# Reordered head and sample loop, four partition groups in the sample stage, partial-sum product a unit later, output weights in five loads

## The diff under test

1. **Head.** `const_ready` waits only for five loads on a semaphore of their own (`head_in`): the constants, `g_mem`, `wmem`, `g_mix`, `kn_mem`. The three first inputs (two memory tiles, the samples) have a buffer and a semaphore each. `W1` is loaded in five column chunks right behind them; the other small loads come later on `c_in`, the window copies last. TensorE does both memory tiles and the samples' transposes before it turns the keys.
2. **Sample loop.** Two update banks (5 and 7) and two buffers `Sbs`; the update of sample `b + 2` is made ahead; the fills stand before the loop and after samples 1 and 3.
3. **Sample stage.** The 8 samples are done as two groups of four, each sample of a group in its own 32 partitions of the same bank, product by product in turn. The values of samples 5 to 7 use the key buffers and are loaded when these are turned. The diagonal blocks are taken once for a group, and the rows are turned by TensorE straight from VectorE's result, with no way through memory. The mask `blk128` moves inside the table of constants.
4. **Gate stage.** The partial-sum product and `WEIGHTS` come one unit later.
5. **Output stage.** Five loads for `wout[:, 3:8]`; the first token tile goes over `k` outside and halves inside, and waits for each load by itself.

```diff
-            load(xt, mem_d[0:128, :], x_in)
-            load(cst[:, :], C_d[:, 0:c_early])
+            load(x_first[0], mem_d[0:128, :], first_in[0])
+            load(cst[:, :], C_d[:, 0:c_early], head_in)
+            load(g_mem[:, :], I["norm_mem_g"][0].rearrange("(p j) -> p j", j=KD), head_in)
+            load(wmem, I["w_mem_kv"][0].rearrange("(p j) n -> p j n", j=KD), head_in)
+            load(x_first[1], mem_d[128:256, :], first_in[1])
+            load(x_first[2][0:8, :], x_s, first_in[2])
...
+            for c in range(NCH):
+                load(W1[:, :, c * CH:c * CH + CH], W1_d[:, :, c * CH:c * CH + CH], w_chunk_in[c])
+            sp_e.wait_ge(xn_ready, 1)
+            load(xt, x_p[0:128, :], x_in)
...
-            dve.wait_ge(c_in, CIN[0])
-            V.tensor_scalar(qn_gain[:, 0:512], qn_gain[:, 0:512], 0.125, None, ALU.mult)
+            dve.wait_ge(head_in, 80)
...
+                    if i is None and h % 2 == 0:
+                        pe.wait_ge(w_chunk_in[c], 16)
...
+                    def update(b):
+                        MM(bank(5 + 2 * (b % 2))[:, 0:256], km8[:, b, :], P[0:8, GV:GV + 256], start=True, stop=True).then_inc(supd_done, 1)
+
+                    update(0)
+                    fill(3)
+                    pe.wait_ge(seT_ready, 1)
+                    update(1)
                     for b in range(NB):
-                        if b:
-                            pe.wait_ge(supd_used, b)
-                        MM(bank(5)[:, 0:256], km8[:, b, :], P[0:8, GV:GV + 256], start=True, stop=True).then_inc(supd_done, 1)
                         pe.wait_ge(sbd_ready, b + 1)
-                        last = MM(bank(6)[0:8, 0:256], qTm[:, b, :], Sb[:, :], start=(b == 0), stop=(b == NB - 1))
+                        last = MM(bank(6)[0:8, 0:256], qTm[:, b, :], Sbs[b % 2], start=(b == 0), stop=(b == NB - 1))
...
-                        if b < 3:
-                            fill(b + 3)
+                        if b + 2 < NB:
+                            update(b + 2)
+                        if b in (1, 3):
+                            fill(4 + b // 2)
...
                 if b >= NVR:
-                    pool.wait_ge(S3["AB_done"], b - NVR + 1)
-                gather(Vs[b % NVR], 1, b, vs_in[b % NVR])
+                    pool.wait_ge(S3["kt_tp"], NKT * (b + 1))
+                gather(Vs[b], 1, b, vs_in[b])
...
+                four = [(b, slice(32 * (b % 4), 32 * (b % 4) + 4)) for b in range(4 * g, 4 * g + 4)]
+                o = bank(5 + 2 * g)[:, 0:64]
...
                 for r in range(NSEL):
-                    MM(o, p(r), Vs[b % NVR][:, r, :], start=False, stop=False, skip_group_check=True)
+                    for b, at in four:
+                        MM(o[at, :], SC[:, 4 * b:4 * b + 4, r], Vs[b][:, r, :], start=False, stop=False, skip_group_check=True)
...
+            for g in range(2):
+                pe.wait_ge(S3["orow_ready"], g + 1)
+                for n in range(2):
+                    last = TR(bank((0, 3)[g])[:, 128 * n:128 * n + 128], orows[:, 2 * g + n, :, :].rearrange("p a b -> p (a b)"), ident)
+                last.then_inc(S3["samT_done"], 1)
...
-        LOGS, WEIGHTS = (18, 36, 54, 72), (20, 38, 56, 74)
+        LOGS, WEIGHTS = (18, 36, 54, 72), (21, 39, 57, 75)
...
-                if u - 1 in LOGS:
-                    i = LOGS.index(u - 1)
+                if u - 2 in LOGS:
+                    i = LOGS.index(u - 2)
...
-            sy.dma_start(wout[:, 3:8, :], wout_d[:, 3:8, :]).then_inc(S4["wout_in"], 16)
+            for k in range(3, KD):
+                sy.dma_start(wout[:, k, :], wout_d[:, k, :]).then_inc(wout_in[k - 3], 16)
```

More of the change, by code:

```diff
@@ L565, in tile @@
                     evacuate(nx, 128, (3, 4))
-            norm(2, NB)
             evacuate(None, NB, range(NCH))
@@ L586, in _, with norm @@
             chain(V.memset(one[:, :], 1.0))
-            dve.wait_ge(c_in, CIN[0])
-            V.tensor_scalar(qn_gain[:, 0:512], qn_gain[:, 0:512], 0.125, None, ALU.mult)
+            dve.wait_ge(head_in, 80)
             V.memset(Sa[:, :], 0.0).then_inc(const_ready, 1)
             dve.wait_ge(const_ready, 1)
-            def norm(k, R, gain):
+            def norm(k, R, gain, used=None):
+                x = x_first[k] if isinstance(k, int) and k < 3 else xt
                 dve.wait_ge(rstd_ready, k + 1)
                 wait_min(dve, xn_tp, k)
-                V.tensor_scalar(xn[0:R, :], xt[0:R, :], rstd[0:R, :], None, ALU.mult).then_inc(xn_ready, 1)
+                V.tensor_scalar(xn[0:R, :], x[0:R, :], rstd[0:R, :], None, ALU.mult).then_inc(xn_ready, 1)
                 dve.wait_ge(xn_tp, k + 1)
+                if used is not None:
+                    dve.wait_ge(kv_done, used)
                 V.tensor_tensor(hTs[:, :, 0:R], bank(0, 2).rearrange("p (j t) -> p j t", j=KD)[:, :, 0:R],
@@ L762, in _ @@
                 for j in range(KD):
-                    last = MM(bank(2), hTs[:, j, :], wmem[:, j, :], start=(j == 0), stop=(j == KD - 1))
+                    last = MM(bank(2 + u), hTs[:, j, :], wmem[:, j, :], start=(j == 0), stop=(j == KD - 1))
                 last.then_inc(kv_done, 1)
+            transposes(2, NB)
+            for u in range(2):
                 pe.wait_ge(mk_ready, u + 1)
                 for a in range(2):
-                    last = TR(bank(7)[:, a * 128:(a + 1) * 128], QN[:, a * 128:(a + 1) * 128], ident)
+                    last = TR(bank(7 - u)[:, a * 128:(a + 1) * 128], QN[:, 256 * u + a * 128:256 * u + (a + 1) * 128], ident)
                 last.then_inc(kv_tp, 1)
-                pe.wait_ge(kv_p, u + 1)
-            pe.wait_ge(w_in_s, 16)
             def project(i, R, *halves):
@@ L885, in tile @@
                     fill(8, 9)
-            transposes(2, NB)
             project(None, NB, *range(2 * NCH))
+            pe.wait_ge(c_in, CIN[0])
             tile(None, NB, ahead=True)
@@ L1393, in build @@
         Vs = [big(NSEL, 64) for _ in range(NVR)]
+        Vs += [Ks[b % NKR] for b in range(NVR, NB)]
         WV = [tt(NWIN, 64) for _ in range(NVR)]
@@ L1613, in _ @@
                 for r in range(2):
-                    last = MM(bank((6, 1, 0, 3)[b % 4])[0:4, 0:256], p(38 + r), MV[b % NVR][:, r, :],
-                              start=(r == 0), stop=(r == 1), skip_group_check=True)
+                    for b, at in four:
+                        last = MM(bank((6, 1)[g])[at, 0:256], SC[:, 4 * b:4 * b + 4, 38 + r], MV[b][:, r, :],
+                                  start=(r == 0), stop=(r == 1), skip_group_check=True)
                 last.then_inc(S3["AB_done"], 1)
-            pe.wait_ge(S3["samT_in"], 32)
@@ L2169, in build @@
         xm_out = [sem(f"xm_out{n}") for n in range(2)]
+        wout_in = [sem(f"w_out_in{n}") for n in range(KD - 3)]
         R_ = lambda t: 128 if t < NT else NB
@@ L2210, in project @@
                     pe.wait_ge(S4["x2_ready"], t - 1)
-                if not t:
-                    pe.wait_ge(S4["wout_in"], 16)
-                for half in range(2):
-                    for k in range(KD):
-                        last = MM(bank(2 * (t % 2) + half)[0:R, :], mT[:, k, C_(t)], wout[:, k, half * 512:half * 512 + 512],
-                                  start=(k == 0), stop=(k == KD - 1))
+                halves = [(half, k) for k in range(KD) for half in range(2)] if t == 0 else [(half, k) for half in range(2) for k in range(KD)]
+                for half, k in halves:
+                    if t == 0 and half == 0 and k >= 3:
+                        pe.wait_ge(wout_in[k - 3], 16)
+                    last = MM(bank(2 * (t % 2) + half)[0:R, :], mT[:, k, C_(t)], wout[:, k, half * 512:half * 512 + 512],
+                              start=(k == 0), stop=(k == KD - 1))
                 last.then_inc(S4["op_done"], 1)
```

208 lines of the change are left out of this document (108 added, 100 removed).

## What the kernel has to compute

```
bi   = rmsnorm(x) @ w_in                    # 1024 x 6556; the first 2460 columns feed the branches, 4096 are merge gates
A    stick-breaking attention (4 heads x 64); the samples attend to 4096 cached positions (cache_sb_k, cache_sb_v)
B    sparse attention (compressed / top-k selected / sliding window); the samples read cache_nsa_*
       o_b = g0 * p_c @ vcmp + g1 * p_s @ vs + g2 * p_w @ vw
C    gated linear attention: s_new = exp(log_a) * s + k v^T ;  o_c = q s_new      (samples: one step from state_gla)
M    cross-attention into 256 memory tokens: kv = rmsnorm(mem) @ w_mem_kv         (samples: cache_mem_k, cache_mem_v)
x   += (sum_i sigmoid(gate_i) * (branch_i @ w_branch_i)) @ w_out
x   += HMoE(rmsnorm(x))                     # top 2 of 4 experts inside the top 1 of 4 groups
```

## Where the time went without the edit

| | us |
|---|---|
| median of 3 runs | 2448.85 |
| lowest, highest | 2442.31, 2452.86 |
| the profiled execution | 2449.8 |
| its span from first to last instruction | 2447.8 |
| mean granted TensorE clock | 0.882 of full speed |
| TensorE busy | 2085.6 (85%) |
| VectorE busy | 859.5 (35%) |
| ScalarE busy | 531.4 (22%) |

### Profiler output for the unedited kernel

One profiled execution on the slowest core, in us unless ns is written; L12 is line 12 of the kernel. 1 busy time (PEld: TensorE's weight loads), 2 busy tenths in 40 slices (PEclk: granted clock), 3 DMA queues, 4 the chain that ended last, 5 costly groups with the idle time before them and its releaser, 6 DMA issues. The chain is left out here.

```text
span 2447.8 us, 26089 instructions
## 1 busy us (share of the span) xinstructions
PE 2085.6 (85%) x9964; PEld 1491.6 (61%) x9964; DVE 859.5 (35%) x1419; ACT 531.4 (22%) x1126; POOL 442.3 (18%) x548
## 2 busy tenths in 40 slices
PE   1868998997689888879869999999979948999992
PEld 0224554554556666679659778788854437777771
DVE  0032223323134465545256655662211141111113
ACT  1102222222056544422021221212100000111110
POOL 0000000000026442010011332331100004333323
PEclk8878999898589888965889999999989969999996
DMA  7001000100102010054264566564421109999316
GB/s 277 14 1 46 24 24 29 30 26 12 53 35 104 35 59 32 14 204 139 72 196 137 181 198 202 182 212 129 144 76 52 52 25 415 386 364 358 109 43 233
DMA packets 136817, 301.24 MB, mean 123 GB/s; under 512 B 28380, under 2 KB 87445, under 8 KB 122197
## 3 DMA queue, kind: packets, MB, share of 16 engines
q0 software_dynamic: 43840, 197.23, 22.0%
q1 hardware_dynamic: 92886, 102.75, 13.0%
HBM read 294.77 MB, written 36.61 MB: 135 GB/s over the span
## 5 line engine op out<-in xcount | busy, mean ns | idle before, releaser
L784 PE MATMUL PS<-arena,OT 128*128 128x492 f32 (+1 forms) x720 | 338.8, 623 | 10.1 <-ACT small L490 7.5
L1961 PE MATMUL PS<-rows_high,gate_high 128*128 128x344 f32 x768 | 262.3, 341 | 15.4 <-DVE rows_low L2083 15.4
L1963 PE MATMUL PS<-rows_high,gate_low 128*128 128x344 f32 x768 | 248.5, 324 | 0.0
L1962 PE MATMUL PS<-rows_low,gate_high 128*128 128x344 f32 x768 | 248.2, 323 | 0.0
L784 PEld LDWEIGHTS PS<-arena,OT 128*128 128x128 f32 (+1 forms) x720 | 135.3, 194 | 179.8 <-issue 162.8
L1961 PEld LDWEIGHTS PS<-rows_high,gate_high 128*128 128x128 f32 x768 | 147.7, 192 | 44.9 <-issue 38.6
L1962 PEld LDWEIGHTS PS<-rows_low,gate_high 128*128 128x128 f32 x768 | 147.4, 192 | 2.0
L1963 PEld LDWEIGHTS PS<-rows_high,gate_low 128*128 128x128 f32 x768 | 147.1, 192 | 0.0
L2215 PE MATMUL PS<-TT,small 128*128 128x512 f32 (+1 forms) x288 | 135.6, 632 | 10.6 <-DMA TT<-in_w_out 10.6
L1967 PE MATMUL PS<-OT,small 128*128 128x344 f32 x384 | 126.5, 452 | 0.0
L2518 PE MATMUL PS<-TT,OT 128*128 128x256 f32 x512 | 118.4, 385 | 6.3 <-DMA arena_last<-in_w_eu,small 4.9
(11 more groups left out here) (495 smaller groups left out, 3365.0 us busy)
## 6 DMA issues: line engine op xcount, KB each, us to landing
gate<-in_w_in SPq DMA_DIRECT2D x32, 512.0 KB
slot_rows<-small SPq DMA_DIRECT2D x32, 512.0 KB, 3.3
arena<-in_w_in SPq DMA_DIRECT2D x1, 9840.0 KB
OT<-in_x_prompt SPq DMA_DIRECT2D x8, 512.0 KB
hT_scratch<-OT SPq DMA_DIRECT2D x8, 512.0 KB
small<-in_w_branch SPq DMA_DIRECT2D x32, 128.0 KB
arena_last<-in_x_prompt SPq DMA_DIRECT2D x8, 512.0 KB
normed_rows<-arena_last SPq DMA_DIRECT2D x8, 512.0 KB, 2.6
```

Source lines behind the costliest of these rows:

```text
L784: last = MM(bank(PBANK[c])[0:R, 0:CH], hTs[:, j, 0:R], W1[:, j, c * CH:(c + 1) * CH], start=(j == 0), stop=(j == KD - 1))
L1961: MM(G, H[:, k, :], hTh[:, k, cols], start=(k == 0), stop=False)
L1962: MM(G, H[:, k, :], hTl[:, k, cols], start=False, stop=False)
L1963: MM(G, L[:, k, :], hTh[:, k, cols], start=False, stop=(k == KD - 1))
```

## A guess before measuring

TensorE, busy 85% of the span, was taken as the bound, so gains come where it stands still or works thinly. 42.6 + 22 + 24 + 3.6 + 8.5 - 7 - 0.3 = 93.4 off 2449.8 gives 2356 us, range 2328 to 2386.

## On the chip

Change in run time: -3.7%.

| | before | after |
|---|---|---|
| median, us | 2447.83 (4 runs) | 2356.94 (4 runs) |
| lowest, highest | 2442.31, 2452.86 | 2354.99, 2360.77 |
| span of the profiled execution | 2447.8 | 2355.5 |
| gate stage, first to last start of its first gate product (L1961, L1995) | 546.9 | 551.7 |

The ratio is 0.9631, with a 95% interval from 0.9607 to 0.9656: 91 us faster. The forecast was 2356 us, 2328 to 2386. In the changed kernel the numbers of some lines are others: L770 and L784 transpose, L778 is the memory product, L801 the projection, L887 and L895 the update and the query product of the sample loop, L1634, L1637 and L1641 the value products, L1995 to L1997 the gate, L1967 the values, L1976 `column`, L2011 the partial-sum product, L2105 its subtraction, L2029 the conversion, L2075 the low weights, L2251 the output.

What follows compares the result with a forecast made beforehand.

Steps and rivals of the forecast that it cites:

- The order's term: Head: second tile's transposes and scaling follow the first product at once; part of the 42.6 us gain to the projection.
- rival (e): Head: const_ready still late because the five loads share the queue with W1; start 22 us later, 2378 us; chance 0.04.
- my 39.5: Head: time in us at which the second memory product ends, after starting at 32.5 and taking 7 us.
- rival (d): Head: projection's weights in short rows crawl; at 67 GB/s all 93 us are gone, slower below that; chance 0.02.
- The layout: Sample loop: hand-made schedule, updates and query products at 0.43 us each, 21.7 us; 22.8 with 1 us for slow gaps.
- TensorE may run slower in the gaps, 1 us: Sample loop: allowance of 1 us for slow TensorE, bringing the loop from 21.7 to 22.8 us.
- The lower bound of 17 us on the gain: Sample loop: gain of 17 us instead of 22 if TensorE runs all small products at half clock.
- the 34 ns: Value products: spacing of passes in four partition groups, taken from the gate stage; 656 passes take 22 us, gain 24.
- rival (c): Value products: group products run at the array's pace, 14 us instead of 22; 2348 us; inside the forecast range, chance 0.62.
- rival (a): Value products: groups don't overlap, TensorE's instruction supply sets 56 ns; 2380 us; chance 0.13.
- the full 15.4: Gate stage: us saved when the later partial-sum product finds its sums ready, before 22.7 us of new costs.
- rival (b): Gate stage: the partial-sum product is free, so the loss of 7 us becomes the full 15.4 gain; 2334 us; chance 0.13.

Runs made afterwards that it cites:

- e5: Changed kernel, but each memory tile's keys normed and turned right behind its product, as before the change: projection at 55.4 us, kernel 2362.2 us.
- e8_loop_fine: Changed kernel with the sample loop's fills handed out two products at a time instead of four: loop 21.7 us, kernel 2347.1 us.
- e4: Changed kernel with 512 of the 656 value-product passes widened from 64 to 128 columns: row 19.0 us without gaps, kernel 2353.5 us.
- e3: Changed kernel with the value products done sample by sample, each in its own partition group: row 46.2 us, kernel 2387.7 us.
- e1: Changed kernel with part 4 undone (partial-sum product and WEIGHTS one unit earlier): gate stage 546.2 us, kernel 2352.9 us in one run.
- e2: Changed kernel with VectorE's subtraction ahead of merge and low weights, ScalarE's weights ahead of its conversion: gate stage 532.6 us, kernel 2335.3 us.
- e9: Changed kernel with part 5 undone (one load for wout[:, 3:8]): 19.0 us from last gate product to first output product, kernel 2371.9 us.

## Looking back

### Why the prediction was right

Differences of the same places in the two profiles, before less after:

| stretch | forecast | measured |
|---|---|---|
| start to samples' projection | 42.6 | 40.6 |
| projection to first update | 0 | 0.3 |
| sample loop | 22 | 18.4 |
| prompt tiles and stage 2 | -0.3 | -1.0 |
| value products | 24 | 28.4 |
| their end to the first gate product | 3.6 | 3.6 |
| gate stage | -7 | -4.8 |
| output's start, to the first tile | 8.5 | 8.0 |
| output, router, experts | 0 | -1.3 |
| sum | 93.4 | 92.2 |

**Head.** The order's term held: e5 puts its place and its waits where the steps had them. The start was 3.2 us late: ScalarE begins at 16.0 us, where I had 12.8 against its 25.8 before. I took the five loads and the inputs as having the queue for themselves. The windows of the changed kernel move 4.8 MB by 15.7 us. The loads that are waited for are 3.8 MB of it (my 3.65 MB had mixed two units), so 1.0 MB of `W1` was already among them, 2.7 us at 389 GB/s. That is rival (e) in small. The five loads are ahead in the queue, but not served alone. The second product took back some of it: it ended 2.0 us behind my 39.5. Two windows of the head (window, length, busy time by engine, PEclk, DMA share, GB/s):

```profile
12.00:14.00 2.00, 0.00 (x0) 0.00 (x0) 0.00 (x0) 0.00 (x0) 0.00 (x0) 1.00 0.77 255
...
20.00:30.00 10.00, 8.65 (x20) 4.54 (x21) 1.88 (x2) 0.56 (x3) 0.00 (x0) 1.00 1.05 391
```

The second is the chunks of `W1` with rows of 1968 bytes at 391 GB/s, so rival (d) never stood. (Its 60 GB/s would have given 2467 us, not 2463.)

**Sample loop.** The layout gave 21.7 us, and with the clock up the loop takes 22.7. The missing microsecond lies in the small products: 16 of them at 0.43 us in my layout and at 0.58 in the trace (e8_loop_fine), a part of it covered. In the profiled execution one fill ran for the most part at half clock. The mis-sized term is "TensorE may run slower in the gaps, 1 us": the price is 1.7 to 3.7 us for each fill that falls in a slow stretch, and runs of the same code differ in how many do, from none to two. That the total of 22.8 meets the 22.7 of the fast loops is luck: the 1 us was meant for the clock and paid for the small products. The lower bound of 17 us on the gain was the right one to keep.

**Value products.** The mis-sized term is the 34 ns. It came from a row of eight passes in which each of the four groups is met only twice, so that the whole 0.24 us are about one pass of 217 ns, and a mean over seven distances tells nothing of a long row. The working that the rows did allow is that each group keeps its own 56 ns and four run side by side: 56 / 4 = 14 ns for 64 columns, and with half of the 217 ns, 109 / 4 = 27 ns for 128, which is what e4 shows. That is rival (c), and it was right about the work: 13.2 us without the gaps, where (c) had 14. The supply of instructions adds 4.4 us of gaps: 17.6 us, between the 14 of (c) and my 22, a mean over the row of 27 ns. The clause of rival (a), "TensorE's instruction supply, not the array", named a limit that exists, at half the price (the 3.45 us between two gaps' ends are 27 ns for each of 128 passes); (a) itself, 56 ns, is refuted by the row of the changed kernel, and e3 shows that only neighbours in different groups escape it. The Trainium skill (TensorE: Matmul & The Clock Gate, "Wait — 56ns, not 53.3ns?") puts the least distance of small matmuls at about 25 ns. Single stretches here show 14 ns, so as a floor for the distance it doesn't hold in this case; as the mean over the row (27 ns) it came nearer than my 34, for another reason.

**Gate stage.** Right in mechanism and place: four new waits, in units 22, 39, 57 and 75, 1.4, 3.75, 5.88 and 3.20 us where I had 3.4, 5.1, 4.7 and 2.7. The load of unit 20 landed in 5.5 us instead of 9.2, so unit 22 cost less. e1 and e2 show the chain: move the subtraction ahead of the low weights, and ScalarE's weights ahead of its conversion, and the waits go. In e2 the stage lies 14.3 us below that of the kernel before: nearly the full 15.4 of the forecast (10.3 of waits, 5.1 of clock), which rival (b) would have had without a mending. The 4.8 us measured against the 7 forecast are within what the stage does from run to run (548.9 to 554.7 us in nine profiles), so how near they came says little.

**Output stage.** 8.0 for 8.5. The wait went as forecast (e9 puts it back), and the first tile took 1.3 us more: seven of its passes ran at half clock before the clock rose, where the kernel before had four. No pass waited for a load; the last of the five had landed at 1723.2 us, 9.2 us after the first was issued. In the profiles of e2, e4 and e8 the same tile takes 15.7 us, so the 1.3 us are the clock of this run, not the order.

The nearness of 2356.9 to 2356 is partly luck. The head and the loop brought 5.6 us less, the value products and the gate stage 6.6 more. What the profile supported was each place within 5 us.

### What to carry to other kernels

When a wait is moved away from an engine, look at what stands ahead of its new releaser in that engine's queue: here a subtraction of 0.4 us behind a conversion that waits for a load turned 14 us of gain into 5 of loss, and moving four lines, two on each of two engines, gave it back. Short products with a stationary operand of few columns belong side by side in different partition groups, and where they come faster than instructions do (here 128 passes in 3.45 us) fewer and wider instructions help: twice the columns cost nothing that could be told, and 400 passes instead of 656 saved 5 us. Let the first engine start on the loads that it reads, not on all that were issued with them.

### What the hardware did that I had not expected

- Passes of 128x4 with 64 moving columns in four partition groups follow each other at 14 ns, those with 128 columns at 27 ns; one sample after another, each in its own group, needs 56 ns (3.85 us for 66).
- Long rows of short products run out of instructions: gaps of up to 2.0 us, 126 to 128 passes apart. In every profile of the row they lie behind some or all of the same four passes (181, 309, 435 and 563), and there is none when the same number of instructions carries twice the columns.
- Whether a fill in the sample loop runs at 3.57 or 5.9 us is not set by the program: the same loop took 22.7 to 29.8 us in nine profiles, and seven of them, from 22.7 to 29.8 us, have the same instructions from the start of the kernel to the end of the loop. The granted clock in the stretch from 110 to 115 us of the changed kernel was 0.50.
- Loads issued ahead of others on one queue are not served alone: 1.0 MB of later loads had been moved when the 3.8 MB ahead of them had landed.
